# Two more landing places for weight chunks, late rows fetched sooner and smaller, and four steps of TensorE moved

## The chip, the cores and the metric

The kernel runs on all 8 cores of one Trainium2 chip. Each core computes 64 of the 512 tokens and reads the whole context that it needs; the cores do not talk to each other. The metric is device microseconds of the slowest core, one launch.

## The reference, cut to what matters

One layer of a hybrid decoder, all in float32. The three mixers (NSA, GLA, MoBA) give `o_a`, `o_b`, `o_c`; the change touches what comes around and after them.

```python
h = rmsnorm(x, norm_mix_pre)
... = split(h @ w_in)                          # 1024 columns in, keys, values, queries, gates of three mixers
merged = g0 * (o_a @ w_branch_a) + g1 * (o_b @ w_branch_b) + g2 * (o_c @ w_branch_c)
x = x + rmsnorm(merged @ w_out, norm_mix_post)
h = rmsnorm(x, norm_ffn_pre)
gate, up = split(h @ w_ffn_in)                 # 2 x 2816 columns
x = x + rmsnorm((silu(gate) * up) @ w_ffn_out, norm_ffn_post)
```

## The kernel before

Weights come from HBM in 152 chunks of up to 512 KB (128 partitions x 1024 floats), in the fixed order `ORDER`: first the keys and values that all tokens need, then queries and gates, then the merge (`mg`, `wb`, `wa`, `wc`), the output projection (`wo`, 8 chunks), the FFN's input (`fi0` to `fi5`, 44 chunks) and its output (`fo`, 22 chunks). The same order holds for every engine: TensorE runs `chunk(c)` for each c, and the other engines walk the same list and do what hangs on a chunk's end (`GROUP_END`, `JOIN_AT`, `KTH`).

A chunk lands in one of 42 places (`HOMES`). Some are free from the start, others are areas of tiles that die on the way; a home's gate says what must be over before the first chunk may land there. The planner loop gives each chunk the home that opens first. SyncE (SP) issues all chunk loads in order from `fetch(c)`: it waits until the chunk that had the home before is used (`used`, line 368) or split into its high and low part (line 437), or for the gate, and it lets at most `FLIGHT` = 20 loads be under way.

Weights that touch all 512 tokens are split by ScalarE (`hi`) and VectorE (`lo`) into two parts and multiplied in three passes; the others, for the core's own 64 tokens, are multiplied as float32. Where TensorE must wait, `busy(n)` gives it n throw-away matmuls.

Steps that the change touches, in order of time:
- the start: TensorE's first matmul waits for the first tile of x, its split and the first weights;
- `rank_rows()`: a small matmul and eight transposes in the middle of the group `gk0`, after its first of eight tiles. They need the rows of `1/rms` that GpSimd computes and that VectorE and ScalarE spread over tiles (`rb`, `lr`, `av`);
- `late_in`: GpSimd fetches three weight rows (`norm_mix_post`, `norm_ffn_pre`, `norm_ffn_post`, each spread over 128 partitions) and the core's own x, 256 KB each, once the score matmuls of the fifth attention unit are done (`s_full`). They land in the area of the dead keys (74 to 82 KiB);
- the hand-over from `wc` to `wo`: VectorE merges the last branch in two halves (`mrg`), TensorE transposes each half, ScalarE copies it to `mrgT`, and `wo` starts;
- the hand-over from `wo` to `fi0`: squares are summed, GpSimd raises the mean to the power -1/2, VectorE forms the normalised row `xn`, TensorE transposes it, ScalarE copies it to `h2s`, and `fi0` starts. VectorE uses two products made ahead (`wboth`, `xw`), and forms the residual row `x1` afterwards with three more operations.

Of the kernel before, what the change touches and what calls it, by code (L numbers as in the profile page):

```python
# [28 lines left out]
P = 128  # L29
# [83 lines left out]
for _n in range(SPLIT_SLOTS + 1, len(SPLITS)):  # L113
    if SPLITS[_n] < FIRST["xt"] + 2 and CHUNKS[SPLITS[_n]][0] == "xt":
# [9 lines left out]
              "mg2": LAST["mg2"], "nsa_values": FIRST["mg2"] + 10,  # L124
# [69 lines left out]
def program(nc, wpack, x_features, x_tokens, x_own, pre_d, shapes_d, pads_d, small_d, by_pair_d, rows_d, out_d):  # L194
    with ExitStack() as ctx:
# [28 lines left out]
        kT = at(74, "kT", [P, 2, SEQ])  # L224
        ckT = at(78, "ckT", [P, 4, SEQ])
# [53 lines left out]
        mrg = at(142, "mrg", [P, D // 2])  # L279
# [8 lines left out]
        wpost = at(74, "wpost", [P, D // 2])  # L288
        wfpre = at(76, "wfpre", [P, D // 2])
        wfpost = at(78, "wfpost", [P, D // 2])  # L290
        xo = at(80, "x_own", [P, D // 2])
        wboth = at(104, "wpost_wfpre", [P, D // 2])
        xw = at(98, "x_own_wfpre", [P, D // 2])
# [59 lines left out]
        late_in = sem("late_in")  # L353
        rows_both, y_sq, y_fold, y_ms, y_rstd = (sem("rows_both"), sem("y_sq"), sem("y_fold"), sem("y_ms"), sem("y_rstd"))
        x1_ready, x1_sq, x1_fold, x1_ms, x1_rstd = (sem("x1_ready"), sem("x1_sq"), sem("x1_fold"), sem("x1_ms"),
# [52 lines left out]
        def _(sp):  # L408
            def fetch(c):
                s, before = SLOT[c], BEFORE[c]  # L410
                landed(sp, c - FLIGHT) if c >= FLIGHT else None
                if before is None:
# [31 lines left out]
            sp.dma_start(pre, pre_d[:, :]).then_inc(x_in[0], 16)  # L444
# [21 lines left out]
        def _(pool):  # L466
# [10 lines left out]
            pool.wait_ge(zeros_ready, 2)  # L477
# [82 lines left out]
        def _(sa):  # L560
# [77 lines left out]
            for c in range(N_CHUNKS):  # L638
# [90 lines left out]
                if end == "wc" or g == "wo" and kth == 1:  # L729
# [9 lines left out]
                if end == "wo":  # L739
                    for half in range(2):  # L740
                        sa.wait_ge(n_full, half + 1)
                        sa.activation(h2s[:, :, :].rearrange("p (a q) i -> p a q i", a=2)[:, :, 2 * half:2 * half + 2, :],  # L742
                                      by_tile(bank[6 + half][:, 0:2 * P]), ACT.Copy).then_inc(h2_ready, 1)
# [15 lines left out]
        def _(ve):  # L759
# [88 lines left out]
            for c in range(N_CHUNKS):  # L848
# [83 lines left out]
                if c == LEVEL_MUL_AT:  # L932
                    ve.wait_ge(zexp, 1)
                    ve.wait_ge(zeros_ready, 4)
# [132 lines left out]
                if g == "wo" and kth == 4:  # L1067

                    ve.wait_ge(late_in, 64)
                    ve.tensor_tensor(wboth[:, :], wpost[:, :], wfpre[:, :], ALU.mult).then_inc(rows_both, 1)  # L1070
                    ve.tensor_tensor(xw[:, :], xo[:, :], wfpre[:, :], ALU.mult).then_inc(rows_both, 1)
                if g == "wo" and kth == 5:
                    ve.wait_ge(y_sq, 1)
                    ve.wait_ge(rows_both, 2)
                    link(ve.tensor_tensor(xn[:, 0:256], bank[0][:, 0:256], wboth[:, 0:256], ALU.mult))
                if g == "fo" and kth == 10:
                    ve.wait_ge(y_sq, 3)
                    link(ve.tensor_tensor(xn[:, 0:256], bank[0][:, 0:256], wfpost[:, 0:256], ALU.mult))
                if end == "wo":
# [3 lines left out]
                    link(ve.tensor_tensor(xn[:, 256:512], bank[1][:, 256:512], wboth[:, 256:512], ALU.mult))  # L1083

                    ve.wait_ge(y_rstd, 1)
                    for half in range(2):
                        cols = slice(256 * half, 256 * half + 256)
                        ve.scalar_tensor_tensor(out=xn[:, cols], in0=xn[:, cols], scalar=stat[:, 31:32], in1=xw[:, cols],
                                                op0=ALU.mult, op1=ALU.add).then_inc(n_ready, 1)
                    for h in range(2):  # L1090
                        cols = slice(256 * h, 256 * h + 256)
                        link(ve.scalar_tensor_tensor(out=x1[:, cols], in0=bank[h][:, cols], scalar=stat[:, 31:32],
                                                     in1=wpost[:, cols], op0=ALU.mult, op1=ALU.mult))
                    ve.tensor_tensor(x1[:, :], x1[:, :], xo[:, :], ALU.add).then_inc(x1_ready, 1)
# [15 lines left out]
            ve.wait_ge(x1_ready, 1)  # L1110
# [4 lines left out]
        def _(te):  # L1115
# [30 lines left out]
            def single_free(g):  # L1146
                n = SINGLE_NO[g]
# [7 lines left out]
            def chunk(c):  # L1155
# [51 lines left out]
                elif cols == P:  # L1207
                    for k in range(KD):
                        if g == "gk0" and k == 1:
                            rank_rows()  # L1210
                        if g == "kc" and k == 5:

                            te.wait_ge(zeros_ready, 2)
# [128 lines left out]

            for c in range(N_CHUNKS):
# [26 lines left out]
                if c == ATTN_AT:  # L1370
                    te.wait_ge(zeros_ready, 4)
# [203 lines left out]
```

## Time and profile before

| | us |
|---|---|
| three runs | 303.62, 293.9, 285.39 (median 293.9) |
| profiled execution, its own time | 283.75 |
| its span on the slowest core (core 5) | 282.0 |
| spans of the eight cores | 279.9 to 282.0 |

The profiled execution's own time is 1.75 us over its span, for what lies around it. The page gives busy times of each engine, then the span in 40 slices: the busy share of an engine in tenths, and the share of time in which the 16 DMA engines moved packets. TensorE's matmuls are pipelined, so their ends are modelled and neighbouring rows overlap a little. One float32 matmul stands as two rows.

### The profile page before, as it was taken

Reading aid. Unit: us, or ns where it says so; the run is one execution under the profiler, and the core shown is the slowest. Engines: PE = TensorE matmul, PEld = TensorE weight load, DVE = VectorE, ACT = ScalarE, POOL = GpSimd, SP = SyncE. Lnnn points to the kernel's source line nnn. Section 1 sums busy time; section 2 is a strip of 40 time slices with the busy share of each in tenths; the row PEclk is TensorE's granted clock in tenths of the full one; section 3 lists DMA queues with packets and bytes.
Section 4 is the critical chain, followed back from the end, with each engine's and each line's share of the span. In section 5 each row is a group of like instructions: output and inputs, shape, how many; then the busy total and the mean of one; then the engine's idle time right before and its main releaser. Section 6 shows DMA issues by size and latency. Waiting matters only on the chain.

```text
span 282.0 us, 4503 instructions; the slowest of 8 cores (279.9 to 282.0 us)
## 1 busy us (share of the span) xinstructions
PE 263.0 (93%) x1722; PEld 170.5 (60%) x1722; DVE 111.2 (39%) x252; ACT 79.7 (28%) x146; POOL 31.3 (11%) x76
## 2 busy tenths in 40 slices
PE   0899899999998999999999989999999999999982
PEld 0898757667756988767588634546563333346641
DVE  1687754787655445214111287643422000000001
ACT  3592355040133142301521035552112311111000
POOL 0111953038000001000000000300000000000000
PEclk9999999999999999999999999999999999999997
DMA  5999999999999989999879999999999999999951
GB/s 88 328 319 326 307 343 256 300 269 318 311 315 332 347 261 294 333 332 339 307 261 271 324 318 314 257 284 352 326 354 339 343 291 321 329 348 347 344 178 37
DMA packets 24697, 84.34 MB, mean 299 GB/s; under 512 B 3000, under 2 KB 3514, under 8 KB 24674
## 3 DMA queue, kind: packets, MB, share of 16 engines
q1 hardware_dynamic: 23988, 81.99, 90.6%
q0 software_dynamic: 608, 1.94, 2.6%
q8 instruction: 14, 0.23, 0.4%
q10 hardware_dynamic: 80, 0.13, 0.1%
q14 instruction: 7, 0.06, 0.1%
HBM read 83.75 MB, written 0.30 MB: 298 GB/s over the span
## 4 chain that ended last, share of the span: by engine, by line
PE 60%; issue 26%; DVE 5%; DMA 3%; SPq 2%; ACT 1%; POOL 1%; POOLq 0%; DVEq 0%
PE bank L1119 57%; DMA xT<-x_features 3%; PE bank L1316 2%; SPq L446 1%; ACT probs L617 1%; DVE kx L891 1%; DVE ckT L882 1%; DVE probs L811 1%; SPq L450 0%; SPq L439 0%; POOL stat L550 0%; POOL stat L485 0%; ACT pT_even L625 0%; DVE probs L835 0%; DVE rb L859 0%
## 5 line engine op out<-in xcount | busy, mean ns | idle before, releaser
L1119 PE MATMUL bank<-w_raw,h_own 128*64 128x512 f32 (+2 forms) x368 | 76.0, 552 | 0.2 <-ACT h_own L742 0.2
L1119 PEld LDWEIGHTS bank<-w_raw,h_own 128*64 128x64 f32 x368 | 25.7, 136 | 38.2 <-issue 34.7
L1119 PE MATMUL bank<-h_hi,w_lo 128*128 128x512 f32 x80 | 32.0, 401 | 0.9 <-DVEq L894 0.6
L1119 PE MATMUL bank<-h_hi,w_hi 128*128 128x512 f32 x80 | 31.2, 390 | 0.0
L1119 PE MATMUL bank<-h_lo,w_hi 128*128 128x512 f32 x80 | 31.2, 390 | 0.0
L787 DVE TENSOR_TENSOR w_lo<-w_raw,w_hi 128x1024 fp32r<-128x1024 f32 (+2 forms) x16 | 20.1, 1258 | 27.4 <-ACT w_hi L583 27.3
L1119 PE MATMUL bank<-w_hi,h_lo 128*128 128x272 f32 (+1 forms) x64 | 23.2, 363 | 7.8 <-DVE w_lo L774 7.8
L1119 PE MATMUL bank<-w_lo,h_hi 128*128 128x272 f32 (+1 forms) x64 | 22.5, 352 | 0.0
L1119 PE MATMUL bank<-w_hi,h_hi 128*128 128x272 f32 (+1 forms) x64 | 22.5, 352 | 0.0
L1119 PE MATMUL bank<-w_raw,act 128*64 128x256 f32 x176 | 20.0, 381 | 1.4 <-DMA w_raw<-wpack 1.4
L1119 PEld LDWEIGHTS bank<-h_hi,w_lo 128*128 128x128 f32 x80 | 15.0, 188 | 7.2 <-issue 4.3
L583 ACT ACTIVATE w_hi<-w_raw 128x1024 fp32r<-128x1024 f32 (+2 forms) x16 | 16.3, 1019 | 10.1 <-PE bank L1119 9.8
L1119 PEld LDWEIGHTS bank<-w_hi,h_lo 128*128 128x128 f32 x64 | 12.9, 202 | 10.2 <-issue 9.0
L1119 PEld LDWEIGHTS bank<-w_raw,act 128*64 128x64 f32 x176 | 12.3, 137 | 8.7 <-DMA w_raw<-wpack 2.7
L1102 DVE TENSOR_TENSOR act<-silu,bank 128x256 f32<-128x256 f32 (+1 forms) x6 | 2.4, 400 | 37.5 <-ACT silu L753 37.5
L1119 PEld LDWEIGHTS bank<-h_hi,w_hi 128*128 128x128 f32 x80 | 15.0, 188 | 3.2
L1119 PEld LDWEIGHTS bank<-h_lo,w_hi 128*128 128x128 f32 x80 | 15.0, 188 | 2.9
L617 ACT ACTIVATE probs<-probs,stat 128x512 f32<-128x512 f32 x12 | 8.6, 716 | 24.2 <-DVE stat L816 24.2
L1119 PEld LDWEIGHTS bank<-w_lo,h_hi 128*128 128x128 f32 x64 | 13.0, 203 | 1.1
L1119 PEld LDWEIGHTS bank<-w_hi,h_hi 128*128 128x128 f32 x64 | 12.9, 201 | 1.3
L602 ACT ACTIVATE ev<-bank,stat 128x512 f32<-128x512 f32 (+1 forms) x7 | 4.6, 659 | 31.5 <-PE bank L1119 31.5
L550 POOL TENSOR_TENSOR stat<-stat,minus_half 128x1 f32<-128x1 f32 x3 | 1.7, 554 | 92.9 <-DVE stat L1106 60.2
(234 smaller groups left out, 346.4 us busy)
## 6 DMA issues: line engine op xcount, KB each, us to landing
w_raw<-wpack SPq DMA_DIRECT2D x142, 512.0 KB, 12.1
xT<-x_features SPq DMA_DIRECT2D x8, 256.0 KB, 7.6
w_raw<-x_tokens SPq DMA_DIRECT2D x4, 512.0 KB, 10.1
w_raw<-wpack SPq DMA_DIRECT2D x2, 420.0 KB, 16.8
skewed<-near_bias POOLq DMA_DIRECT2D x2, 384.0 KB, 9.4
w_raw<-wpack SPq DMA_DIRECT2D x3, 136.0 KB, 6.4
w_raw<-wpack SPq DMA_DIRECT2D x1, 408.0 KB, 7.3
shapes<-shapes SPq DMA_DIRECT2D x1, 400.0 KB, 10.6
```

Of the source, the lines that this page charges most:

```text
L446: sp.dma_start(xT[:, k, :], x_features[k * P:(k + 1) * P, :]).then_inc(x_in[k], 16)
L550: return pool.tensor_tensor(stat[:, dst:dst + 1], stat[:, src:src + 1], minus_half[:, 0:1], ALU.pow)
L583: sa.activation(split_of(c)[0][:, 0:n], raw[SLOT[c]][:, 0:n], ACT.Copy, scale=by).then_inc(w_hi, 1)
L602: sa.activation(ev[:, n % 2, 0:n_cols], single_bank(g)[:, 0:n_cols], ACT.Copy, scale=by).then_inc(ev_full, 1)
L617: sa.activation(probs[:, t % 4, :], probs[:, t % 4, :], ACT.Exp, bias=stat[:, 40 + t:41 + t], scale=-1.0, accum_out=stat[:, 52 + t:53 + t] ...
L787: ve.tensor_tensor(low[:, 0:n], raw[SLOT[c]][:, 0:n], high[:, 0:n].bitcast(F32), ALU.subtract).then_inc(w_lo, 1)
L811: ve.tensor_tensor_reduce(probs[:, t % 4, 0:NEAR_AT], bank[6 + y][:, 0:NEAR_AT], pads[:, 0:NEAR_AT], -1.0, 3e38, ALU.add, ALU.min, stat[:, ...
L882: ve.tensor_tensor(ckT[:, m, :], bank[m][:, :], rrow[:, :], ALU.mult).then_inc(ck_out, 1)
L891: ins = ve.tensor_tensor(kx[64 * odd:64 * odd + 64, int(end == "vc"), :, 32 * grp:32 * grp + 32], src, by, ALU.mult)
L1102: ve.tensor_tensor(act[:, 4 * f:4 * f + q, :], silu[:, f % 2, 0:q, :], by_tile(bank[3][:, 0:P * q])[:, 1], ALU.mult).then_inc(f_act, 1)
L1119: return te.matmul(out, lhs, rhs, start=start, stop=stop, skip_group_check=True)
L1316: last = te.transpose(bank[2 - y][:, P * kt:P * kt + P], probs[:, t % 4, P * kt:P * kt + P], ident)
```

## The change

Homes: the area at 74 KiB (the NSA keys) becomes a home once the four NSA score units are done, and the area at 78 KiB (MoBA keys) becomes a fourth home of the gate `attention`. That makes 44. `FLIGHT` goes from 20 to 18.

Late rows: of the three weight rows only `norm_mix_post` is still fetched spread out; `norm_ffn_pre` comes as 8 columns beside `norm_mix_pre`, and `norm_ffn_post` as a row of 4 KB that a matmul spreads and ScalarE copies. The wide row, x and the columns are fetched when the GLA's output is out (`ob_ready`), into places that are dead by then; the short row after the NSA value matmuls. `row_full` and `row_out` are new semaphores for it.

TensorE: eight throw-away matmuls on a tile of ones ahead of the first chunk; `rank_rows()` one tile later; the two transposes of `mrg` one chunk earlier, without throw-away matmuls ahead of them; at the end of `wo` one throw-away matmul and the spreading matmul in place of three throw-away ones. The transposed row is now `x1` itself, and VectorE multiplies by the `norm_ffn_pre` columns where ScalarE only copied. `wboth`, `xw` and the three later operations on `x1` go.

```diff
-         + [(56, "mg2", None), (86, "nsa_values", None)]
-         + [(kib, "attention", None) for kib in (82, 90, 94)])
+         + [(56, "mg2", None), (74, "nsa_keys", None), (86, "nsa_values", None)]
+         + [(kib, "attention", None) for kib in (82, 90, 94, 78)])
-FLIGHT = 20
+FLIGHT = 18
-              "mg2": LAST["mg2"], "nsa_values": FIRST["mg2"] + 10,
+              "mg2": LAST["mg2"], "nsa_keys": FIRST["mg2"] + 6, "nsa_values": FIRST["mg2"] + 10,
+                    elif gate == "nsa_keys":
+                        sp.wait_ge(s_full, NSA_UNITS)
...
+            pool.memset(early_ones[:, :], 1.0).then_inc(zeros_ready, 1)
...
-            pool.wait_ge(s_full, NSA_UNITS + 1)
-            for dst, src in ((wpost, rows_d[0]), (wfpre, rows_d[1]), (wfpost, rows_d[2]), (xo, x_own)):
+            pool.wait_ge(ob_ready, 1)
+            for dst, src in ((wpost, rows_d), (xo, x_own), (stat[:, 144:152], pre_d[:, KD:])):
                 pool.dma_start(dst[:, :], src).then_inc(late_in, 16)
+            pool.wait_ge(pv_done, NSA_UNITS + 1)
+            pool.dma_start(row[:, :], row_d).then_inc(late_in, 16)
...
-                if end == "wc" or g == "wo" and kth == 1:
+                if (g, kth) in (("wc", 2), ("wo", 0)):
...
-                    for half in range(2):
-                        sa.wait_ge(n_full, half + 1)
-                        sa.activation(h2s[...], by_tile(bank[6 + half][:, 0:2 * P]), ACT.Copy).then_inc(h2_ready, 1)
                     sa.wait_ge(y_sq, 2)
-                    sa.wait_ge(x1_ready, 1)
+                    sa.wait_ge(n_ready, 2)
                     sa.activation(junk[:, :], x1[:, :], ACT.Square, accum_out=stat[:, 33:34]).then_inc(x1_sq, 1)
+                    sa.wait_ge(row_full, 1)
+                    sa.activation(wfpost[:, :], single_bank("wc")[:, :], ACT.Copy).then_inc(row_out, 1)
...
-                if g == "wo" and kth == 4:
-                    ve.wait_ge(late_in, 64)
-                    ve.tensor_tensor(wboth[:, :], wpost[:, :], wfpre[:, :], ALU.mult).then_inc(rows_both, 1)
-                    ve.tensor_tensor(xw[:, :], xo[:, :], wfpre[:, :], ALU.mult).then_inc(rows_both, 1)
                 if g == "wo" and kth == 5:
                     ve.wait_ge(y_sq, 1)
-                    ve.wait_ge(rows_both, 2)
+                    ve.wait_ge(late_in, 64)
...
-                        ve.scalar_tensor_tensor(out=xn[:, cols], in0=xn[:, cols], scalar=stat[:, 31:32], in1=xw[:, cols],
+                        ve.scalar_tensor_tensor(out=x1[:, cols], in0=xn[:, cols], scalar=stat[:, 31:32], in1=xo[:, cols],
                                                 op0=ALU.mult, op1=ALU.add).then_inc(n_ready, 1)
-                    for h in range(2):
-                        link(ve.scalar_tensor_tensor(out=x1[:, cols], in0=bank[h][:, cols], ...))
-                    ve.tensor_tensor(x1[:, :], x1[:, :], xo[:, :], ALU.add).then_inc(x1_ready, 1)
+                    weights = stat[:, 144:152].rearrange("p (a q) -> p a q", a=2)
+                    for half in range(2):
+                        ve.wait_ge(n_full, half + 1)
+                        ve.tensor_tensor(h2s[...], by_tile(bank[6 + half][:, 0:2 * P]), weights[...], ALU.mult).then_inc(h2_ready, 1)
...
-                        if g == "gk0" and k == 1:
+                        if g == "gk0" and k == 2:
                             rank_rows()
...
+            te.wait_ge(zeros_ready, 1)
+            for _ in range(8):
+                mm(bank[7][:, 0:256], early_ones[:, 0:P], early_ones[:, :], True, True)
...
-                if end == "wc" or g == "wo" and kth == 1:
+                if (g, kth) in (("wc", 2), ("wo", 0)):
                     half = int(g == "wo")
-                    busy(2) if end == "wc" else None
                     te.wait_ge(m_merged, half + 1)
...
                 if end == "wo":
-                    busy(3)
+                    te.wait_ge(late_in, 64)
+                    mm(single_bank("wc")[:, :], shapes[0:2, K_LEVEL:K_LEVEL + P], row[:, :], True, True).then_inc(row_full, 1)
+                    busy(1)
```

## Rows read from the trace of the kernel before

**Rows 1.** The page: span, and busy time, share and instructions of each engine.
```profile
span 282.0 us, 4503 instructions; the slowest of 8 cores (279.9 to 282.0 us)
...
PE 263.0 (93%) x1722; PEld 170.5 (60%) x1722; DVE 111.2 (39%) x252; ACT 79.7 (28%) x146; POOL 31.3 (11%) x76
```

**Rows 2.** Stretches of 10 us: busy of each engine, clock, DMA share, GB/s.
```profile
140.00:150.00 10.00, 10.00 (x48) 8.21 (x47) 2.26 (x2) 1.78 (x3) 0.00 (x0) 1.00 0.79 243
...
180.00:190.00 10.00, 10.00 (x84) 4.90 (x78) 5.11 (x22) 5.53 (x14) 2.22 (x4) 1.00 0.97 266
```

**Rows 3.** PE's waits over the span: total us, times, longest.
```profile
PE bank L1119 <- DMA w_raw<-wpack: 1.4, 3, 0.8
```

**Rows 4.** PE in order of time at the end: start, us, operation, idle before.
```profile
255.67 15.76 PE L1119 MATMUL bank<-w_raw,act 128*64 128x256 f32 x144
272.19 1.08 PE L1119 MATMUL bank<-w_raw,act 128*64 128x256 f32 x8 [0.76 <-DMA w_raw<-wpack]
...
274.98 1.08 PE L1119 MATMUL bank<-w_raw,act 128*64 128x256 f32 x8 [0.15 <-DMA w_raw<-wpack]
```

**Rows 5.** DMA from 225 to 270 us; chunk issues with median us to landing.
```profile
DMA packets 4065, 14.85 MB, mean 330 GB/s; under 512 B 447, under 2 KB 447, under 8 KB 4062
...
w_raw<-wpack SPq DMA_DIRECT2D x20, 512.0 KB, 19.7
```

**Rows 6.** SP's waits, and its chunk issues, from 165 to 185 us.
```profile
SPq L368 <- PE bank L1119: 16.2, 7, 3.9
...
w_raw<-wpack SPq DMA_DIRECT2D x9, 512.0 KB, 7.5
```

**Rows 7.** Late rows: issue, time to landing; and when ScalarE wrote ob and oa.
```profile
181.14 0.62 POOL L547 DMA_DIRECT2D wpost<-norm_rows  x1 [72.56 <-PE bank L1119]
...
x_own<-x_own POOLq DMA_DIRECT2D x1, 256.0 KB, 11.9
...
118.04 0.48 ACT L704 ACTIVATE ob<-bank,small 128x256 f32<-128x256 f32 x1 [4.54 <-PE bank L1393]
...
188.53 0.36 ACT L720 ACTIVATE oa<-bank 128x256 f32<-128x256 f32 x1
```

**Rows 8.** The start: PE's first matmuls, the same later (min/median/max ns), VectorE's fifth split.
```profile
7.77 0.57 PE L1119 MATMUL bank<-w_hi,h_lo 128*128 128x272 f32 x1 [7.77 <-DVE w_lo L774]
8.14 0.43 PE L1119 MATMUL bank<-w_lo,h_hi 128*128 128x272 f32 x1
8.36 0.43 PE L1119 MATMUL bank<-w_hi,h_hi 128*128 128x272 f32 x1
...
L1119 PE MATMUL bank<-w_hi,h_lo x25: 284/288/292, 12.8 to 21.8; 128*128 128x272 f32 x25
...
14.48 0.98 DVE L843 SCALAR_TENSOR_TENSOR h_lo<-xT,stat,h_hi 128x512 fp32r<-128x512 f32 x1 [0.81 <-ACT h_hi L634]
```

**Rows 9.** PE's first row of rank_rows in order of time.
```profile
30.40 0.35 PE L1119 MATMUL bank<-stat,shapes 64*128 64x1 f32 x2 [0.75 <-DVE lr L864]
```

**Rows 10.** From wc to wo: merge, throw-away matmuls, first matmuls of wo.
```profile
198.15 0.42 DVE L1064 TENSOR_TENSOR mrg<-mrg,mtmp 128x256 f32<-128x256 f32 x1
199.23 1.13 PE L1119 MATMUL bank<-shapes 128*128 128x256 f32 x4
...
201.14 1.95 PE L1119 MATMUL bank<-w_raw,mrgT 128*64 128x256 f32 x16 [0.56 <-ACT mrgT L732]
```

**Rows 11.** From wo to fi0, in order of time.
```profile
207.62 0.42 DVE L1075 TENSOR_TENSOR xn<-bank,wpost_wfpre 128x256 f32<-128x256 f32 x1 [6.07 <-ACT junk L738]
...
209.62 1.54 PE L1119 MATMUL bank<-shapes 128*128 128x256 f32 x6
...
210.80 0.88 DVE L1088 SCALAR_TENSOR_TENSOR xn<-xn,stat,x_own_wfpre 128x256 f32<-128x256 f32 x2 [0.44 <-POOL stat L550]
211.34 0.83 PE L1450 MATMUL bank<-shapes,xn 128*128 128x128 f32 x4 [0.17 <-DVE xn L1088]
211.81 0.78 ACT L742 ACTIVATE h_own<-bank 128x256 f32<-128x256 f32 x2 [2.50 <-PE bank L1450]
```

More of the change, by code:

```diff
@@ L224, in program @@
         kT = at(74, "kT", [P, 2, SEQ])
+        early_ones = at(74, "early_ones", [P, 256])
         ckT = at(78, "ckT", [P, 4, SEQ])
@@ L287, in program @@
         junk = at(46, "junk", [P, D // 2])
[L288 to L293, printed above, removed]
+        wpost = at(142, "wpost", [P, D // 2])
+        row = at(147, "wfpost_row", [2, D // 2])
+        wfpost = at(65.3125, "wfpost", [P, D // 2])
+        xo = at(63.125, "x_own", [P, D // 2])
         h2s = at(100, "h2_own", [P, KD, OWN])
@@ L352, in program @@
         oa_ready, oc_ready = sem("oa_ready"), sem("oc_ready")
-        late_in = sem("late_in")
-        rows_both, y_sq, y_fold, y_ms, y_rstd = (sem("rows_both"), sem("y_sq"), sem("y_fold"), sem("y_ms"), sem("y_rstd"))
-        x1_ready, x1_sq, x1_fold, x1_ms, x1_rstd = (sem("x1_ready"), sem("x1_sq"), sem("x1_fold"), sem("x1_ms"),
+        late_in, row_full, row_out = sem("late_in"), sem("row_full"), sem("row_out")
+        y_sq, y_fold, y_ms, y_rstd = (sem("y_sq"), sem("y_fold"), sem("y_ms"), sem("y_rstd"))
+        x1_sq, x1_fold, x1_ms, x1_rstd = (sem("x1_sq"), sem("x1_fold"), sem("x1_ms"),
                                                      sem("x1_rstd"))
@@ L1082, in _ @@
                     ve.wait_ge(y_sq, 2)
-                    link(ve.tensor_tensor(xn[:, 256:512], bank[1][:, 256:512], wboth[:, 256:512], ALU.mult))
+                    link(ve.tensor_tensor(xn[:, 256:512], bank[1][:, 256:512], wpost[:, 256:512], ALU.mult))
                     ve.wait_ge(y_rstd, 1)
@@ L1087, in _ @@
                         cols = slice(256 * half, 256 * half + 256)
-                        ve.scalar_tensor_tensor(out=xn[:, cols], in0=xn[:, cols], scalar=stat[:, 31:32], in1=xw[:, cols],
+                        ve.scalar_tensor_tensor(out=x1[:, cols], in0=xn[:, cols], scalar=stat[:, 31:32], in1=xo[:, cols],
                                                 op0=ALU.mult, op1=ALU.add).then_inc(n_ready, 1)
-                    for h in range(2):
-                        cols = slice(256 * h, 256 * h + 256)
-                        link(ve.scalar_tensor_tensor(out=x1[:, cols], in0=bank[h][:, cols], scalar=stat[:, 31:32],
-                                                     in1=wpost[:, cols], op0=ALU.mult, op1=ALU.mult))
-                    ve.tensor_tensor(x1[:, :], x1[:, :], xo[:, :], ALU.add).then_inc(x1_ready, 1)
+                    weights = stat[:, 144:152].rearrange("p (a q) -> p a q", a=2)
+                    for half in range(2):
+                        ve.wait_ge(n_full, half + 1)
+                        ve.tensor_tensor(h2s[:, :, :].rearrange("p (a q) i -> p a q i", a=2)[:, :, 2 * half:2 * half + 2, :],
+                                         by_tile(bank[6 + half][:, 0:2 * P]),
+                                         weights[:, :, 2 * half:2 * half + 2].unsqueeze(3).broadcast_to([P, 2, 2, OWN]),
+                                         ALU.mult).then_inc(h2_ready, 1)
                 if g == "fi0" and kth == 3:
@@ L1146, in single_free @@
             def single_free(g):
+                te.wait_ge(row_out, 1) if g == "fi1" else None
                 n = SINGLE_NO[g]
@@ L1454, in _ @@
                     te.wait_ge(x1_sq, 1)
+                    te.wait_ge(h2_ready, 2)
                     te.wait_ge(y_ms, 1)
@@ L1461, in shape_constants @@
     i, j = np.arange(P)[:, None], np.arange(P)[None, :]
+    out[0, K_LEVEL:K_LEVEL + OWN] = out[1, K_LEVEL + OWN:K_LEVEL + P] = 1
     out[:, K_IDENT:K_IDENT + P] = i == j
@@ L1557 @@
     x = a["x"][0]
-    rows = np.stack([halves_down(np.broadcast_to(a[n][0], (OWN, D)))
-                     for n in ("norm_mix_post", "norm_ffn_pre", "norm_ffn_post")])
+    rows = halves_down(np.broadcast_to(a["norm_mix_post"][0], (OWN, D)))
     shared = {"wpack": pack_weights(a), "shapes": shape_constants(), "small_params": pack_small(a), "bias_by_pair": bias_by_pair(a),
-              "norm_rows": np.ascontiguousarray(rows),
-              "norm_pre": np.ascontiguousarray(a["norm_mix_pre"][0].reshape(KD, P).T)}
+              "norm_rows": np.ascontiguousarray(rows), "norm_row": np.ascontiguousarray(a["norm_ffn_post"][0].reshape(2, D // 2)),
+              "norm_pre": np.ascontiguousarray(np.concatenate([a[n][0].reshape(KD, P).T for n in ("norm_mix_pre", "norm_ffn_pre")], 1))}
     maps = []
@@ L1571 @@
     out = nc.dram_tensor("x_out", (OWN, D), F32, kind="ExternalOutput").ap()
-    program(nc, t["wpack"], t["x_features"], t["x_tokens"], t["x_own"], t["norm_pre"], t["shapes"], t["pads"], t["small_params"], t["bias_by_pair"], t["norm_rows"], out)
+    program(nc, t["wpack"], t["x_features"], t["x_tokens"], t["x_own"], t["norm_pre"], t["shapes"], t["pads"], t["small_params"], t["bias_by_pair"], t["norm_rows"], t["norm_row"], out)
     results = run_bass_kernel_spmd(nc, maps, core_ids=list(range(N_CORES))).results
```

23 lines of the change are left out of this document (11 added, 12 removed).

## The prediction

> **What bounds the kernel now.** I read the page first. TensorE is busy for 263.0 of 282.0 us [rows 1], and over long stretches the DMA engines are as full, so neither total says which of them sets the end. The next view is what TensorE waits for. Over the whole span it waits for a weight load three times, 1.4 us together [rows 3], and the three are its last three chunks: 0.76 us ahead of the first, 0.15 us ahead of the last, which leaves 0.47 for the middle one [rows 4]. Up to 271 us no load was late.
>
> In the FFN's output stage 144 rows, 8 to a chunk, take 15.76 us [rows 4], so a chunk costs TensorE 15.76 / 18 = 0.88 us. The loads bring 330 GB/s [rows 5], so one chunk of 524,288 bytes takes 1.59 us. TensorE thus eats what was loaded ahead, and the two streams meet three chunks before the end. From 255.67 + 15.76 = 271.43 to 274.98 + 1.08 = 276.06 us three chunks take 4.63 us where 3 x 0.88 = 2.63 would do: 2.0 us are lost there. After that comes a tail that the change leaves as it is.
>
> So there are two paths of nearly the same length, and the end is the later of them. A shorter TensorE path alone would only wait longer at the end, and earlier loads alone can give back 2.0 us at most. I sum the two apart.
>
> **Loads: the late rows.** GpSimd issues them from 181.14 us, and the last of the four lands after 11.9 us [rows 7]. They are 4 x 256 KB = 1.05 MB, 3.2 us at 330 GB/s, and they share the engines with the chunks in a stretch that moves only 266 GB/s at a DMA share of 0.97 [rows 2]. The change drops half of them and brings the other half forward to the end of the write of ob at 118.04 + 0.48 us [rows 7]. That half, 1.6 us, delays the chunks queued at 118. It costs nothing, for two reasons: no chunk before the last three is late [rows 3, 4], and between 140 and 150 us the share is 0.79 [rows 2], which is 2.1 us in which all that had been issued was in and no place was free; that idle time takes up the 1.6 us. If that cover were gone, the cost would be the 1.6 us again. The short row and the columns are a few KB.
>
> **Loads: the places.** Taking 3.2 us of rows out of the stream gives 3.2 us only if chunks can take their place. From 165 to 185 us SP stands 16.2 of 20 us waiting for a chunk to be used, and issues 9 [rows 6], where 20 / 1.59 = 12.6 would fit. The stream is short of places just where the rows went, and without new homes the DMA engines would idle in that gap. The two new homes give two chunks, 1.05 MB, as much as the rows were: by the planner's rule the key area goes to the fourth chunk of `fi1`, ahead of a home that opens at the end of `mg2`, and all later chunks move up one home, then two. So I put the rows' 3.2 us down as gained. Further, what SP waits for is TensorE, so a head start of TensorE before that stage (1.1 us, below) is handed on to the loads: 4.3 us. The lower bound is 1.6 us, the bytes that vanish, if the places open too late. The upper one adds the slow stretch at full rate, 10 x (1 - 266/330) = 1.9 us: 6.2 us. I take 4.3, as SP's waits are the nearest rows. `FLIGHT` at 18 costs nothing: 19.7 us to landing [rows 5] over 1.59 is 12.4 loads under way at the fullest. If 18 did bind, SP would wait with the engines still full.
>
> **TensorE: the start.** Its first matmuls of 272 columns take 0.43 us and begin 0.22 us apart, the same form from 12.8 us on takes 0.288 [rows 8]; 25 of each of three kinds from 12.8 to 21.8 us are 0.12 us apart. 272 columns in 0.22 us is 1.2 per ns: the early ones run at the lower of the clock's two levels, 1.2 GHz, after an idle start. The eight throw-away matmuls run while TensorE stands idle until 7.77 us. Price: three of them take 1.54 us at the high level [rows 11], 0.51 each, so some 1.03 at the low one. The first fast row came 5.0 us after the first matmul. From about 1 us on that is five slow ones to 6 us and three fast ones to 7.6 us, just ahead of 7.77. If all eight stayed slow they would end at 9.2 us and cost 1.4.
>
> What can be gained is capped by VectorE. The fifth tile's split ends at 14.48 + 0.98 = 15.46 us [rows 8]. The 75 fast matmuls are 6.25 of 8 tiles of 12, so tile five began 2.25 x 12 x 0.12 = 3.3 us after 12.8, at 16.1. At most 0.7 us, at least -1.4; I take 0.4, because gaps remain between the tiles. The Trainium skill, page "TensorE: Matmul & The Clock Gate", section "Part 1: The HAM clock gate", says that activity releases the throttle and that idleness brings it back; the trace agrees with the first half. By the second half the pause after the eight could undo them, and the sum would be 0.4 us smaller.
>
> **TensorE: rank_rows.** It stands idle 0.75 us ahead of them, until VectorE's `lr` [rows 9]. One tile more ahead is three matmuls of 512 columns; at 0.12 us for 272 columns that is 0.7 us of cover, so 0.7 is gained (0 to 0.75). What hangs on these rows starts at the same moment as before. Start and rank_rows: 1.1 us (bounds -1.4 and 1.45).
>
> **TensorE: from wc to wo.** Before, two throw-away matmuls begin at 199.23 us when `wc` is over, then come transposes and a copy, and `wo` at 201.14, of which 0.56 us is waiting for the copy [rows 10]. The first half is merged at 198.15 + 0.42 = 198.57. After the change its transposes stand after the third chunk of `wc`, one chunk (0.88 us) before that end, at 198.4: a wait of 0.2, then two of the four transposes that take 0.83 [rows 11], 0.4, then the last chunk, and `wo` begins near 199.9, or 1.2 us sooner. The copy, 0.78 / 2 = 0.39 us by the like ones of [rows 11], is hidden beside that last chunk; without it the whole 0.39 would show. The second half is merged 2 x 0.42 us after `wc` ends, at about 200.8, and `wo`'s first chunk ends at 200.8 too, so there I expect 0.1 us of wait; the 0.56 us wait is part of the 1.2. I take 1.3, since the split of the halves over two chunks saves a restart; bounds 0.8 and 1.5.
>
> **TensorE: from wo to fi0.** The chain to `xn` is the same. Then VectorE multiplies from the bank, 0.42 us [rows 11], where ScalarE copied in 0.39. VectorE ends its second half at 211.68, the first two transposes end at about 211.34 + 0.42 = 211.76, so it is free when they come. The spreading matmul is 512 columns, twice a throw-away one: with one of these 1.54 us, the same as the three, and it lies in the wait for the transposes, which begin at 211.34. Sum 0 (bounds -0.5 and 0.2). The products made ahead and the three operations on `x1` leave VectorE, which was not awaited for them.
>
> **The sum.** TensorE: 1.1 + 1.3 + 0 + 2.0 at the end, if the loads allow it, is 4.4 us. Loads: 4.3 us. The later decides: 4.3 us off the profiled execution's own 283.75 (span 282.0 and 1.75 around it) is 279.5 us, 1.5% less. The profiled execution is 3.5% below the median of the three runs shown, 293.9, and near the lowest, 285.39; I forecast for one like it.
>
> **Rivals.** First: the rows were hidden anyway. If the stretch from 180 on stays short of places, or its 266 GB/s is what all cores together get, only the vanished 0.52 MB counts: 1.6 us, and TensorE stands longer at the end, 282.1 us. For it speaks SP's 16.2 us of waiting [rows 6], against it that both homes open in that stretch. Second, more: the lowest run, 285.39, is 1.6 us over the profile. If such extra time is more waiting for loads at the end, two chunks loaded ahead remove it too, and against such a run the gain is 1.6 + 4.3 = 5.9 us, to 279.5 from 285.4, or TensorE's upper bounds hold (1.45 + 1.5 + 0.2 + 2.0 = 5.2) and the time is 278.5; that is at or past 2%, which is about what a measurement of this kernel can tell from no change. Third, slower: the short row. It is issued after the NSA values, about when oa is written at 188.53 [rows 7], and both VectorE's first product at 207.62 less 1.1 and TensorE at the end of `wo` now wait for it. With 11.9 us [rows 7] it is there at 200.4. With the 19.7 us of a chunk in a full queue [rows 5] it is there at 208.2 and costs 1.7. From 22 us on it eats the whole gain; at 30 us it costs 12 and gives 291. Against it: GpSimd's rows landed in 11.9 at most with chunks under way.
>
> **How the numbers follow.** Forecast 0.50 (278.5 to 281), first rival 0.22, second 0.20, third 0.08. Predicted 279.5 us. The range goes down to 277, under TensorE's upper bounds, and up to 287, over the first rival and over a run that lies 1.6 us above its profile, and takes in the milder half of the third. Faster by over 2%: 0.22, the second rival and 0.02 from the lower edge of the forecast; within 2%: 0.70, the rest of the forecast and the first rival; slower: 0.08.
>
> **What would show it.** The 272-column matmuls at 0.29 from the first on; no idle ahead of rank_rows; `wo` starting without throw-away matmuls, 1.2 us nearer to the end of `wc`; SP waiting less from 165 to 200 us with no GpSimd load there; and at the end no wait for a load, or one under 0.5 us. The forecast is wrong if the last chunk lands less than 3 us sooner, or if TensorE waits for `late_in`.

## The result, and the profile after

The changed kernel takes 283.56 us (median of 7 executions, lowest 282.26), the kernel before 293.9 (lowest 285.39) beside it. The ratio is 0.9903 [0.9884, 0.9921], about 2.8 us; the prediction had 4.3. A second measurement on another chip gave 0.9917 [0.9891, 0.9943], 2.4 us. In some executions a group of cores was held at a lower clock (cores 0 and 1 in the profiles of `no_homes`, `no_homes_3` and `best_nowarm_2`; all cores at times in the first runs of four kernels, `handover_back_full`, `best`, `best_nowarm` and `no_homes_2`); ratios, means, counts and comparisons by core below leave those cores or executions out.

The profiled execution takes 283.56 us of its own (before 283.75), its slowest core is again core 5. The page:

```profile
span 281.8 us, 4524 instructions; the slowest of 8 cores (278.2 to 281.8 us)
...
PE 266.1 (94%) x1732; PEld 171.3 (61%) x1732; DVE 108.9 (39%) x249; ACT 79.6 (28%) x145; POOL 31.0 (11%) x77
```

What TensorE of core 5 waits for, in all (us, times, longest):

```profile
PE bank L1119 <- DVE w_lo L776: 1.9, 1, 1.9
...
PE bank L1119 <- DMA w_raw<-wpack: 1.4, 3, 1.0
...
PE bank L1119 <- DVE w_lo L789: 1.0, 1, 1.0
```

The 1.4 us for loads are there as in [rows 3]. New is a wait of 1.0 us for `w_lo` of line 789, the split of a later group's weights: it stands ahead of `kc`, the second group. The list has a second one, ahead of `vc`, under "issue". TensorE of core 5 in order of time shows both, and where each step went:

```profile
1.11 5.30 PE L1119 MATMUL bank<-early_ones 128*128 128x256 f32 x16 [1.11 <-POOL minus_half L477]
8.30 0.36 PE L1119 MATMUL bank<-w_hi,h_lo 128*128 128x272 f32 x1 [1.89 <-DVE w_lo L776]
8.50 0.28 PE L1119 MATMUL bank<-w_lo,h_hi 128*128 128x272 f32 x1
...
21.34 0.29 PE L1119 MATMUL bank<-w_hi,h_hi 128*128 128x272 f32 x1
22.59 0.47 PE L1119 MATMUL bank<-h_hi,w_lo 128*128 128x512 f32 x1 [0.96 <-DVE w_lo L789]
...
30.79 0.35 PE L1119 MATMUL bank<-stat,shapes 64*128 64x1 f32 x2 [0.16 <-issue]
...
44.45 0.39 PE L1119 MATMUL bank<-h_hi,w_hi 128*128 128x512 f32 x1
45.72 0.47 PE L1119 MATMUL bank<-h_hi,w_lo 128*128 128x512 f32 x1 [0.88 <-issue]
...
199.03 0.44 PE L1447 MATMUL bank<-shapes,mrg 128*128 128x128 f32 x2 [0.25 <-DVEq L1068]
...
201.52 0.44 PE L1447 MATMUL bank<-shapes,mrg 128*128 128x128 f32 x2 [0.18 <-DVEq L1068]
...
210.70 0.83 PE L1457 MATMUL bank<-shapes,x 128*128 128x128 f32 x4
211.75 3.65 PE L1119 MATMUL bank<-w_raw,h_own 128*64 128x512 f32 x16 [0.21 <-DVE h_own L1091]
...
271.00 1.08 PE L1119 MATMUL bank<-w_raw,act 128*64 128x256 f32 x8 [1.04 <-DMA w_raw<-wpack]
...
273.56 2.31 PE L1119 MATMUL bank<-w_raw,act 128*64 128x256 f32 x16 [0.21 <-DMA w_raw<-wpack]
```

The first real matmuls take 0.28 where [rows 8] had 0.43; the idle time ahead of rank_rows is 0.16 for the 0.75 of [rows 9]. The same places before, not shown yet, are the last matmul of the first group `av` and the first of `kc`, and the last of `gk1` and the first of `vc`:

```profile
22.08 0.29 PE L1119 MATMUL bank<-w_hi,h_hi 128*128 128x272 f32 x1
22.33 0.47 PE L1119 MATMUL bank<-h_hi,w_lo 128*128 128x512 f32 x1
...
44.73 0.39 PE L1119 MATMUL bank<-h_hi,w_hi 128*128 128x512 f32 x1
45.38 0.47 PE L1119 MATMUL bank<-h_hi,w_lo 128*128 128x512 f32 x1 [0.27 <-issue]
```

`av` ends 0.74 us sooner (21.34 for 22.08), but `kc` did not wait before and now waits for its split, and it begins at 22.59 for 22.33.

For rank_rows, measure from their start. To the last matmul of `gk1`: 14.33 us before, 13.66 after; 0.67 are gained. To the first of `vc`: 14.98 and 14.93; all but 0.05 are gone. VectorE and then ScalarE of core 5 say why:

```profile
34.10 2.42 DVE L893 TENSOR_TENSOR kx<-bank,x_rstd_rows 64x256 f32<-64x256 f32 x4
36.61 1.23 DVE L789 TENSOR_TENSOR w_lo<-w_raw,w_hi 128x1024 fp32r<-128x1024 f32 x1
37.87 0.69 DVE L880 TENSOR_TENSOR gkT<-bank,x_rstd_rows 128x512 f32<-128x512 f32 x1
38.47 1.40 DVE L901 TENSOR_SCALAR zmin<-bank,small 128x512 f32<-128x512 f32 x2
44.39 1.23 DVE L789 TENSOR_TENSOR w_lo<-w_raw,w_hi 128x1024 fp32r<-128x1024 f32 x1 [4.52 <-ACT w_hi L587]
```

```profile
39.25 0.69 ACT L664 ACTIVATE zln<-bank,small 128x512 f32<-128x512 f32 x1 [1.21 <-DVE zmin L901]
39.97 1.06 ACT L667 ACTIVATE zln<-zln 128x1024 f32<-128x1024 f32 x1
41.05 1.28 ACT L668 ACT_TABLE_LOAD   x1
42.35 1.06 ACT L668 ACTIVATE zln<-zln 128x1024 f32<-128x1024 f32 x1
43.31 1.04 ACT L587 ACTIVATE w_hi<-w_raw 128x1024 fp32r<-128x1024 f32 x1
```

From `kx` to `vc`'s split these two engines run without a gap that TensorE could close: `kx`, which multiplies by the rows, the split of `gk1`, `gkT`, `zmin`, then Abs, Exp, a table load, Ln, and only then the high part of `vc`'s weights. The chain hangs on rank_rows, which start when `lr` is there, one tile earlier or later.

From `wc` to `fi0`: from the first matmul of `vc` to the transposes after `wo` it was 211.34 - 45.38 = 165.96 us [rows 11], now 164.98. That is 0.98, all of it at the hand-over.

The loads of core 5: two stretches (busy times of five engines, then clock, DMA share, GB/s), SP's wait from 165 to 185 us, GpSimd's issue of the first late row, and the stretch at the end:

```profile
140.00:150.00 10.00, 10.00 (x48) 8.21 (x47) 2.45 (x2) 1.67 (x3) 0.00 (x0) 1.00 1.04 314
180.00:190.00 10.00, 10.00 (x86) 5.02 (x84) 5.09 (x22) 5.66 (x15) 0.55 (x1) 1.00 0.98 291
```

```profile
SPq L367 <- PE bank L1119: 14.9, 6, 3.9
```

```profile
119.16 0.62 POOL L549 DMA_DIRECT2D wpost<-norm_rows  x1 [10.27 <-ACT ob L708]
```

```profile
DMA packets 3994, 14.57 MB, mean 324 GB/s; under 512 B 448, under 2 KB 448, under 8 KB 3990
```

The idle stretch before 150 us is filled (314 for 243 GB/s), that from 180 on carries chunks, not rows (291 for 266, [rows 2]), and SP waits 14.9 us for 16.2 and issues 10 chunks for 9 [rows 6]; from 225 us on the rate is 324 GB/s for 330 [rows 5]. Yet the last chunk landed only 1.4 us earlier in the mean over the cores (-3.8 to +0.7), while the lead at chunk 102 had been 4.6.

### The profile page after: what moved, and what is told of

It reads as the page before. It is cut to its first block, busy times and chain, and to the rows that moved or that the text cites. A ratio compares the mean times of both kernels' runs of the same rounds, so it can differ in the third digit from the quotient of the medians.

```text
span 281.8 us, 4524 instructions; the slowest of 8 cores (278.2 to 281.8 us)
## 1 busy us (share of the span) xinstructions
PE 266.1 (94%) x1732; PEld 171.3 (61%) x1732; DVE 108.9 (39%) x249; ACT 79.6 (28%) x145; POOL 31.0 (11%) x77
## 4 chain that ended last, share of the span: by engine, by line
PE 62%; issue 23%; DVE 5%; DMA 3%; ACT 2%; SPq 2%; POOLq 0%; POOL 0%; DVEq 0%; ACTq 0%
PE bank L1119 59%; DMA xT<-x_features 3%; PE bank L1317 2%; SPq L447 1%; DVE kx L893 1%; ACT probs L621 1%; DVE ckT L884 1%; DVE probs L813 1%; ACT xT L594 0%; SPq L451 0%; DVE w_lo L789 0%; SPq L440 0%; ACT pT_even L629 0%; DVE probs L837 0%; ACT w_hi L587 0%
## 5 line engine op out<-in xcount | busy, mean ns | idle before, releaser
L1119 PE MATMUL bank<-w_hi,h_lo 128*128 128x272 f32 (+1 forms) x64 | 22.2, 348 | 2.5 <-DVE w_lo L776 1.9
L1119 PE MATMUL bank<-w_hi,h_hi 128*128 128x272 f32 (+1 forms) x64 | 21.7, 340 | 0.0
L1119 PE MATMUL bank<-w_lo,h_hi 128*128 128x272 f32 (+1 forms) x64 | 21.7, 339 | 0.0
L1119 PEld LDWEIGHTS bank<-w_hi,h_lo 128*128 128x128 f32 x64 | 12.0, 188 | 5.4 <-issue 4.0
L1119 PEld LDWEIGHTS bank<-w_hi,h_hi 128*128 128x128 f32 x64 | 12.0, 188 | 1.3
L1119 PEld LDWEIGHTS bank<-w_lo,h_hi 128*128 128x128 f32 x64 | 12.0, 188 | 1.2
```

Of the source, the lines that this page charges most:

```text
L1119: return te.matmul(out, lhs, rhs, start=start, stop=stop, skip_group_check=True)
```

## The experiments

**The theory** after these traces: TensorE's path became the later one, as two of its terms were too large; rank_rows gave nothing (the chain above), the hand-over 0.98, of which 0.05 goes between `wo` and `fi0`. **The rival**: each step gave what was forecast, and something later took it back, above all the loads. A kernel's progress is read from the end of each chunk on TensorE, core by core. Up to chunk 8 the cores scatter by some 1 us with the arrival of the first loads; after it two profiles of one kernel keep their distance to 0.1 us, unless the clock falls in one of them (below), so a step shows well there.

**Without the throw-away matmuls at the start** (`no_warm`):

```diff
-            te.wait_ge(zeros_ready, 1)
-            for _ in range(8):
-                mm(bank[7][:, 0:256], early_ones[:, 0:P], early_ones[:, :], True, True)
```

> The changed kernel without its eight throw-away matmuls at the start. Theory (what follows the first tiles hangs on the chain of squares through VectorE, GpSimd and ScalarE, so a quicker start is not kept): the first 272-column matmuls begin 0.22 us apart again instead of 0.12, some of the first four tiles end up to 0.7 us later, and from the end of chunk 8 on the mean over the eight cores is within 0.3 us of the changed kernel; time within 0.3%. Rival (the 0.4 us of the prediction are real): the mean over the cores is 0.4 us later from chunk 8 on and stays so.

The first matmuls took 0.43 again, up to 11.1 us in core 5. `vc` ended at 51.02 us in the mean over the cores, against 50.60 to 50.96 in five profiles of kernels with them on the same chip: 0.1 to 0.4, within the scatter. Inconclusive by itself; see `best_nowarm_2`.

**rank_rows after the first tile again** (`rank_back`):

```diff
-                        if g == "gk0" and k == 2:
+                        if g == "gk0" and k == 1:
```

> The changed kernel with rank_rows after the first tile of gk0 again. Theory (the rows themselves start when lr is ready, in both places, and the VectorE and ScalarE chain behind them sets when the split of vc is there): gk0 ends 0.6 to 0.7 us later, TensorE's gap ahead of vc shrinks from about 1.0 to about 0.3 us, and the end of vc and all that follows is within 0.1 us of the changed kernel; time within 0.3%. Rival (the 0.7 us of the prediction are gained and lost somewhere later): vc ends 0.6 to 0.7 us later than in the changed kernel.

As the theory had it. Core 5 of that run, PE in order of time:

```profile
30.01 0.35 PE L1119 MATMUL bank<-stat,shapes 64*128 64x1 f32 x2 [0.75 <-DVE lr L866]
...
44.97 0.47 PE L1119 MATMUL bank<-h_hi,w_lo 128*128 128x512 f32 x1 [0.24 <-issue]
```

14.96 us from rank_rows to `vc`, as before (14.98) and after (14.93); the gap ahead of `vc` is small again. In the mean over the cores, rank_rows to the end of `vc` takes 20.71 us before, 20.68 after and 20.70 here. Moving rank_rows gives 0 at `vc`. Its executions took 281.28 and 281.77 us, within the 281.21 to 283.66 of the changed kernel on that chip.

**The old hand-over** (`handover_back`; ScalarE's condition likewise):

```diff
-                if (g, kth) in (("wc", 2), ("wo", 0)):
+                if end == "wc" or g == "wo" and kth == 1:
+                    busy(2) if end == "wc" else None
```

> The changed kernel with the old hand-over from wc to wo (transposes of the first half after the end of wc behind two throw-away matmuls, those of the second half after wo's second chunk). Theory: wo's chunks end 0.95 us later in every core, and this is the only step on TensorE that the change gained; in the time it shows as 0.3 to 0.95 us more, since the slowest cores wait for loads at the end and the wait shrinks by what TensorE loses. Rival one: 1.3 us later, as predicted. Rival two (the loads are handed the head start): the last chunk lands later by as much, and the time rises by the full amount.

The step itself is 0.99 in every core: chunk 75 to chunk 80 takes that much longer. But five of eight cores then lost another 1.7 us between the end of `wo` and the 94th chunk, which nobody had expected, and the executions took 284.25, 283.33 and 284.31 us, no less than the kernel before (283.0 and 283.5). Core 6 in two views, one stretch (its length, PE busy, clock, DMA share, GB/s) and PE in order of time:

```profile
205.00:215.00 10.00, 9.79 (x60) 0.90 1.01 324
```

```profile
209.85 1.12 PE L1119 MATMUL bank<-wfpost_row,shapes 2*128 2x512 f32 x2
...
212.54 5.35 PE L1119 MATMUL bank<-w_raw,h_own 128*64 128x512 f32 x16 [0.21 <-DVE h_own L1091]
```

The first 16 rows (eight matmuls) of `fi0` take 5.35 us where the changed kernel took 3.65: the granted clock fell to the lower of its two levels, 1.2 GHz, for a part of them. TensorE had been busy 9.79 of the 10 us, but with the spreading matmul on 2 rows, one throw-away matmul and transposes, where the kernel before had three full throw-away ones [rows 11].

**Both kernels on one chip** (`after_again`, `before_again`, unchanged):

> The changed kernel itself, on another chip, beside the kernel before. Theory A (the lead of the loads, 4.6 us at chunk 102 in the first pair of profiles, was given back because all cores together cannot get more in the last 70 us): against the kernel before on the same chip the last chunk lands 1 to 2 us earlier in the mean over the cores, as in the first pair (1.4). Theory B (it was given back because that execution's memory was slower in that stretch, 328 against 330 and 331 against 346 GB/s): the lead stays near 4 us and the last chunk lands 3 to 4.5 us earlier. TensorE's progress from chunk 8 on is the same as in the first profile but for a shift of up to 1.5 us in each core.

> The kernel before, on the same chip as the run above and for comparison with it. TensorE's progress as in its first profile but for a shift of up to 1.5 us in each core; the last chunks wait for loads in most cores, for 0 to 2 us.

This is as theory B had it. The last chunk landed 3.75 us earlier in the mean over the cores (1.9 to 5.7); the lead was 5.0 at chunk 102 and 3.9 at chunk 140. About 1 us of it goes between 185 and 205 us in both pairs (mean of the cores 304 and 302 GB/s after, 318 and 319 before, at a DMA share of 0.97 for 0.99), where SP waits for TensorE about half of the time in both kernels. From 205 to 225 us, at a share of 1.00 throughout, the first pair has 333 GB/s after and 344 before, the second 337 and 336; why the first pair lost more there stays unexplained. In `before_again` all eight cores wait for loads at the end, in `after_again` none. Core 5 of the one, its waits; core 0 of the other, PE in order of time, with the last 21 chunks in one run:

```profile
PE bank L1119 <- DMA w_raw<-wpack: 1.1, 4, 0.5
```

```profile
254.58 18.35 PE L1119 MATMUL bank<-w_raw,act 128*64 128x256 f32 x168
```

TensorE's own path, mean over the cores: 0.35 sooner at the end of `vc`, 0.99 at the hand-over, 1.4 at the end, less 0.05 ahead of `fi0` and 0.2 for one core whose clock fell; 2.5 us. But the slowest core gained only 0.7: it is the one whose clock had fallen, to 0.90 from 205 to 215 us, which cost it 1.7 us from `wo` to the 94th chunk:

```profile
205.00:215.00 10.00, 9.79 (x60) 0.90 1.01 323
```

**The split of `vc` ahead of the z chain** (`split_early`):

```diff
-    SPLIT_AT.setdefault(max(SPLITS[...], SPLITS[_n] - 5), []).append(_n)
+    SPLIT_AT.setdefault(FIRST["gk0"] + 1 if CHUNKS[SPLITS[_n]][0] == "vc" else max(SPLITS[...], SPLITS[_n] - 5), []).append(_n)
```

> The changed kernel with the split of vc's weights moved on ScalarE and VectorE ahead of the z chain (one chunk index earlier). Theory (rank_rows one tile later did give its 0.65 us, and the late split of vc took them): TensorE's gap of 1.0 us ahead of vc falls under 0.2 us, and all that follows is 0.8 to 1.0 us earlier; the time falls by 0.3 to 1.0 us, the less the more the slowest core waits for loads at the end. Rival (z is late next: zmin, Abs, Exp and Ln move back by 1.2 us): the gap is gone at vc and comes back, 0.5 us or more of it, as a wait for z or the decay before chunk 30, time unchanged.

ScalarE and VectorE, core 5 (`vc`'s high part, then its low part):

```profile
35.44 1.06 ACT L587 ACTIVATE w_hi<-w_raw 128x1024 fp32r<-128x1024 f32 x1 [5.64 <-PE bank L1119]
```

```profile
37.63 1.22 DVE L789 TENSOR_TENSOR w_lo<-w_raw,w_hi 128x1024 fp32r<-128x1024 f32 x1
```

The gap ahead of `vc` is gone; from chunk 7 to chunk 8 TensorE gains 1.13 to 1.23 us on the changed kernel in every core and keeps it to the last chunk. From rank_rows to the end of `vc` it is 19.50 us for 20.70. So rank_rows' 0.65 were there to be had, and about as much again; the rival, a new wait for z, did not come. The time, 0.9900 [0.9868, 0.9932], does not set it apart from the changed kernel's 0.9917 on that chip; in its profiled execution the slowest core, 0, is one whose clock fell at the start (below).

**The late rows at their old moment** (`rows_late`):

```diff
-            pool.wait_ge(ob_ready, 1)
+            pool.wait_ge(s_full, NSA_UNITS + 1)
```

> The changed kernel with the wide row, x and the columns fetched when the fifth unit's scores are done, as before, not when the GLA's output is out. Theory (the bytes count, not when they come, as the engines are full on both sides): chunks near number 74 land about 2 us earlier, chunks near number 102 1 to 2 us later, the last one within 0.5 us in the mean over the cores; time within 0.3%. Rival (fetching them into the idle stretch before 150 us hides them): the last chunk lands 1.6 us later and the time is up to 1.6 us longer.

Chunk 73 landed 2.1 us earlier, chunk 102 1.45 later, the last one 0.66 later, and no core waits at the end. 0.9912 [0.9893, 0.9930], the same as the changed kernel. Fetching them earlier is worth 0.7 us of loads and no time that shows.

**Without the two places** (`no_homes_3`; `no_homes` before it was expected to land the last chunk 0 to 0.7 us later, and landed it 1.1 later):

```diff
-         + [(56, "mg2", None), (74, "nsa_keys", None), (86, "nsa_values", None)]
-         + [(kib, "attention", None) for kib in (82, 90, 94, 78)])
+         + [(56, "mg2", None), (86, "nsa_values", None)]
+         + [(kib, "attention", None) for kib in (82, 90, 94)])
```

> The changed kernel without its two new landing places, once more. Theory (places are worth what the late loads could not use): against the changed kernel on a chip with undisturbed cores the last chunk lands 1 to 2 us later in the mean over the cores, and some cores wait for it, up to 0.5 us. Rival one (worth the two chunks, as predicted): 2.5 to 3.2 us later, and most cores wait. Rival two (worth nothing): within 0.5 us.

Against `after_again` the last chunk landed 1.8 us later in the mean over cores 2 to 7 (1.1 in `no_homes`), and three cores of each run waited for it again, as core 6 here:

```profile
272.96 1.08 PE L1119 MATMUL bank<-w_raw,act 128*64 128x256 f32 x8 [0.17 <-DMA w_raw<-wpack]
```

Cores 0 and 1 landed theirs some 14 us after the others, which may have left these more of the memory, so 1.1 to 1.8 may be low; no run shows it.

**The spreading matmul over 128 rows** (`handover_full_2`, on the old hand-over, where five cores had fallen): the row's place is zeroed, the rest of it adds zeros.

```diff
-        row = at(147, "wfpost_row", [2, D // 2])
+        row = at(147, "wfpost_row", [P, D // 2])
...
+            link(pool.memset(row[:, :], 0.0))
...
-                    mm(single_bank("wc")[:, :], shapes[0:2, K_LEVEL:K_LEVEL + P], row[:, :], True, True)
+                    mm(single_bank("wc")[:, :], shapes[:, K_LEVEL:K_LEVEL + P], row[:, :], True, True)
```

> The old hand-over with the spreading matmul over 128 rows, once more (in the first run all cores were throttled at times through the whole execution; no core fell to the half clock between wo and fi0). Theory (two rows count for little as activity): no fall between wo and fi0 in any of the eight cores, where five of eight fell with two rows, and 0.8 to 1.7 us less time than there; against the kernel before 0.992 to 0.997. Rival (the pauses let it fall, whatever the rows): three to six cores fall.

In no core did the clock fall. Core 6 again, the stretch and PE in order of time:

```profile
205.00:215.00 10.00, 9.60 (x68) 1.00 0.99 316
```

```profile
210.40 1.10 PE L1120 MATMUL bank<-wfpost_row,shapes 128*128 128x512 f32 x2
...
213.17 3.65 PE L1120 MATMUL bank<-w_raw,h_own 128*64 128x512 f32 x16 [0.21 <-DVE h_own L1092]
```

The mean core is 1.03 us faster than in `handover_back`. That is one profile of each; in the other three executions of each, cores 4 to 7 take 280.0 us with 2 rows and 279.8 with 128 in the mean, so how often the clock falls behind the old hand-over is not shown. Over all profiles: with the 2-row matmul the clock fell there in 5 of 8 cores behind the old hand-over and in 4 of 48 behind the new one; with 128 rows in none of 32, and with three throw-away matmuls in none of 16. Why it falls in one core and not in the next stays open.

**Early split and 128 rows together** (`best_2`, `best_3`), without the early throw-away matmuls (`best_nowarm_2`), and with ten of them and two more when the first weights have landed (`best_warm`):

> The changed kernel with the early split of vc and the spreading matmul over 128 rows, once more. Theory: 0.8 us earlier than the changed kernel from vc on, no fall between wo and fi0: 0.984 to 0.988 of the kernel before. Rival (falls come whatever the rows): 0.987 to 0.991, as with the early split alone.

> The run above without the eight throw-away matmuls at the start, once more. Theory (they give about 0.2 us and in a few cores the clock falls back after them): within 0.3% of the run above. Rival (the prediction's 0.4 us are real): 0.4 us or more slower.

> The best version so far (early split of vc, spreading matmul over 128 rows) with ten throw-away matmuls at the start in place of eight, and two more when the first weights have landed, so that the pause ahead of the first real matmul is at most about 2 us where it was 1.9 to 3.4. Theory (the clock falls back in the longer pauses, which cost the first core 2 us in 3 of 9 executions): no core with a mean clock under 0.990, the slowest core never more than 2.5 us behind the mean; median 0 to 1 us less than the run below. Rival (the extra matmuls delay the first real ones): 0.2 to 0.5 us more in every core.

> The best version so far, as it is, beside the run above. Theory: 0.984 to 0.988 of the kernel before, with executions in which one core is 2 us behind the others. Rival: 0.989 or more.

`best_2` came to 0.9901 [0.9848, 0.9953], `best_warm` to 0.9882 [0.9820, 0.9944]; `best_3` leaves two executions, 280.96 and 279.75 us, beside 283.52 to 285.95 of the kernel before, too few for an interval. By these intervals no gain over the changed kernel is shown, and that of `best_2` does not decide between its theory and its rival. More can be read from cores 4 to 7, of which every execution there counts: the slowest of the four takes 278.3 us in the mean of 10 executions of `best_2`, 281.3 in 13 of the kernel before, 2.9 less; for the changed kernel it was 280.4 against 282.6, 2.2 less. Without the early matmuls it is 278.9 (mean of the four cores 278.0 for 277.6), so these give about 0.4 us, the rival's number. `best_warm` stands at 278.7 beside 278.5 of `best_3`: no gain shown.

What it was to cure was seen in 2 of the 72 cores profiled with eight throw-away matmuls, core 2 of the changed kernel's first profile and core 0 of `split_early`. These two and, for comparison, core 0 of the first profile, PE in order of time:

```profile
9.69 0.36 PE L1119 MATMUL bank<-w_hi,h_lo 128*128 128x272 f32 x1 [2.08 <-DVE w_lo L776]
...
10.32 0.43 PE L1119 MATMUL bank<-w_lo,h_hi 128*128 128x272 f32 x1
```

```profile
10.54 0.57 PE L1119 MATMUL bank<-w_hi,h_lo 128*128 128x272 f32 x1 [3.38 <-DVE w_lo L776]
10.90 0.43 PE L1119 MATMUL bank<-w_lo,h_hi 128*128 128x272 f32 x1
```

```profile
8.99 0.36 PE L1119 MATMUL bank<-w_hi,h_lo 128*128 128x272 f32 x1 [2.75 <-DVE w_lo L776]
9.19 0.29 PE L1119 MATMUL bank<-w_lo,h_hi 128*128 128x272 f32 x1
```

After pauses of 2.08 and 3.38 us the matmuls take 0.43 again: the clock fell back to 1.2 GHz. After 2.75 us they keep 0.29. Of the six cores that paused 2.07 us or more four kept their clock, so the length of the pause alone does not decide. The core with 3.38 ended its kernel 2.1 us behind the die's median.

## Why the prediction was wrong

**What bounds it: right as far as it went.** The two paths met one to five chunks before the end in all cores of the second profile of before, and in five of eight of the first. After the change TensorE's is the later one in all eight cores there; in the first profile two cores still lose 1.0 and 2.5 us to loads, a third 0.15.

**rank_rows: the step that failed.** "What hangs on these rows starts at the same moment as before" was taken as a reason that the 0.7 us are kept. It is the reason that they are not: what hangs on them is the chain to `vc`'s split, which was already the next thing late, 0.27 us ahead of `vc` in the trace of before. The term of 0.7 us had to be about 0: gained 0.67, kept 0.05; `rank_back` and `split_early` show it from both sides.

**The hand-over: mis-sized.** 1.3 was forecast, 0.98 to 0.99 is the size. The second half's wait was put at 0.1 and is 0.17 to 0.18, the first half's at 0.2 and is 0.25, and the saved restart of 0.1 did not appear.

**The start: 0.4 forecast, 0.1 to 0.4 measured.** That VectorE caps it held, but at another place than the fifth tile: in core 5 `av` ended 0.74 us sooner, and `kc` then waited 0.96 for VectorE's part of its weights. In the mean over the cores the wait ahead of `kc` went from 0.29 to 0.48 us in the first pair and from 0 to 0.38 in the second. It is the step of rank_rows once more: TensorE moved its wait to the next group. The eight were over at 6.41 us in core 5, not at 7.6, and the pause behind them, 1.89 us, did not undo them; pauses of 2.08 and 3.38 in two other cores did, one of 2.75 did not. The Trainium skill, page "TensorE: Matmul & The Clock Gate", section "Part 1: The HAM clock gate", has the throttle come back with idleness; the trace agrees in these two cores, not in the one that paused 2.75 us, and the fall between 205 and 215 us came with no gap over 0.21 us. There the measurement decides.

**From wo to fi0: the sum of 0 missed the clock.** In time the exchange is even: 0.05 us more (0.21 us ahead of `fi0` for 0.17). The prediction weighed the spreading matmul against throw-away ones by its columns, "the same as the three", and not by what the clock made of it. Where the clock fell, the step cost 1.7 us, and in `after_again` and `rows_late` the core in which it fell is the slowest of eight.

**The end: 2.0 us were the slowest core's.** In the profile that the prediction read, three cores lost nothing there and the mean is 0.65. In the first pair the mean core got back 0.2, and core 5, the slowest, lost 2.5 where it had lost 2.0; on the second chip the cores got back 0.4 to 2.9, 1.4 in the mean.

**Loads: 4.3 forecast, 1.4 and 3.75 measured.** The first pair alone would have made the first rival right (only the vanished bytes count, 1.6), and by the prediction's own sign, less than 3 us, the forecast wrong; the second fits the forecast's mechanism. Why the two differ stays open; the profile of before in the first pair is not one of the executions beside the changed kernel. Of the head start of 1.1 us that it counted on 0.35 came. The places are worth some 1.1 to 1.8, against the 1.6 to which the rows' other half comes, the idle time before 150 us took up the early rows, and `FLIGHT` did not bind (12 or 13 loads under way at the most). The third rival did not happen: the short row landed 5.7 us after its issue. But the loads were no longer the later path, so their 3.75 is not the time's.

**The sum.** TensorE in the mean core of the second pair: 0.35 + 0 + 0.99 + 1.4 - 0.05 = 2.7 us for the forecast 4.4, less 0.2 for the fall of the clock. In the first pair it is 0.1 + 0 + 1.0 + 0.2 - 0.05 = 1.3 us, and the slowest cores there are only 0.2 apart. The times, 2.8 and 2.4 us, are taken over more executions: the profiled one of before, 283.75, was faster than any of the seven beside the changed kernel (285.39 and more). So that one pair's mean core comes near them is in part luck. The second rival did not happen: against executions 1.6 us and more over the profile it had 5.9 us, and 2.8 came.

## What to carry over

When a step off the critical engine's list is moved to give another engine cover, ask what hangs on that step and when it is next awaited: an engine that only moves its wait gains nothing until the chain behind is moved too. Price a replacement for filler work in clock as well as in time, since one core of eight whose clock falls can set the time. And where transfers scatter from execution to execution, compare two kernels on one chip before a lead or its loss is explained.

## What the runs showed of the hardware

The granted clock can fall without a pause: in core 6 of `handover_back` TensorE was busy 9.79 of 10 us between 205 and 215 us, its longest gap 0.21, and the clock of that stretch was 0.90. The spreading matmul there runs on 2 rows; where it runs on 128 rows in the same length (1.10 us for 1.12), the clock fell in none of 32 cores. Behind a pause at the start the clock fell back in two cores (2.08 and 3.38 us) and not in another (2.75 us). And the rate of the loads differs from one execution and chip to the next: at a DMA share of 1.00 the cores' mean from 205 to 225 us was 344 GB/s in one execution of the kernel before and 336 in another.
